# Attention of an encoder layer: the order of scores, values, and the end of a query group

**Profile.** The page is one execution under the profiler, slowest core; times in us unless marked ns, Lnnn a source line. Parts: engine busy times, 40 slices in busy tenths (PEclk is TensorE's granted clock), DMA queues, the critical chain, the costliest instruction groups (busy, mean ns, idle before and its releaser), DMA issues.

```text
span 1941.8 us, 31846 instructions; the slowest of 8 cores (1924.9 to 1941.8 us)
## 1 busy us (share of the span) xinstructions
PE 1788.0 (92%) x11676; PEld 916.0 (47%) x11676; DVE 752.0 (39%) x1658; ACT 639.9 (33%) x1165; POOL 207.9 (11%) x291
## 2 busy tenths in 40 slices
PE   6899999999999898988888899877999999999997
PEld 3454445554354364455655534423344444555555
DVE  3322232342328978433766353133422123222233
ACT  3222211211222233686867534153211121111222
POOL 1112000110018012010110000000011200011000
PEclk8999999999999988698988999988999999999999
DMA  7677705553028334765765322153047870355222
GB/s 167 103 118 98 108 1 130 67 66 45 1 33 213 60 101 114 138 89 114 112 106 108 66 44 44 28 103 44 1 55 91 106 107 0 44 66 66 44 87 88
DMA packets 189283, 153.98 MB, mean 79 GB/s; under 512 B 15762, under 2 KB 173580, under 8 KB 188092
## 3 DMA queue, kind: packets, MB, share of 16 engines
q0 software_dynamic: 152896, 91.93, 35.6%
q1 hardware_dynamic: 36236, 60.01, 10.2%
HBM read 209.57 MB, written 33.51 MB: 125 GB/s over the span
## 4 chain that ended last, share of the span: by engine, by line
PE 76%; DVE 7%; ACT 6%; issue 4%; DMA 3%; POOL 2%; SPq 1%; DVEq 0%; ACTq 0%; POOLq 0%
PE pp L742 17%; PE pp L713 16%; PE pp L706 16%; PE pp L1914 6%; PE pp L2356 3%; PE pp L2823 3%; PE pp L2295 2%; ACT sq L572 2%; PE pp L884 2%; POOL s5et L1357 1%; ACT P L2426 1%; PE pp L600 1%; PE pp L1831 1%; PE pp L2274 1%; DVE s5yt L1798 1%
## 5 line engine op out<-in xcount | busy, mean ns | idle before, releaser
L706 PE MATMUL pp<-xn,wg 128*128 128x512 bf16 (+1 forms) x1760 | 363.0, 348 | 7.0 <-DVE xn L608 4.5
L713 PE MATMUL pp<-xn,wu 128*128 128x512 bf16 (+1 forms) x1760 | 362.3, 349 | 1.4 <-DMA wu<-w_ffn_gu 1.4
L742 PE MATMUL pp<-h,wd 128*128 128x512 bf16 (+1 forms) x1760 | 335.3, 352 | 5.5 <-DVE h L811 3.9
L811 DVE TENSOR_TENSOR h<-pp,sg 128x512 bf16<-128x512 f32 (+1 forms) x220 | 134.6, 612 | 486.8 <-PE pp L713 458.4
L767 ACT ACTIVATE sg<-pp 128x512 bf16<-128x512 f32 (+1 forms) x220 | 117.2, 533 | 490.3 <-PE pp L706 486.6
L742 PEld LDWEIGHTS pp<-h,wd 128*128 128x128 bf16 x1760 | 159.2, 99 | 174.5 <-issue 17.2
L706 PEld LDWEIGHTS pp<-xn,wg 128*128 128x128 bf16 x1760 | 159.2, 98 | 174.2 <-issue 12.8
L713 PEld LDWEIGHTS pp<-xn,wu 128*128 128x128 bf16 x1760 | 159.9, 98 | 169.4 <-issue 5.2
L2426 ACT ACTIVATE P<-pp,kb 128x768 bf16<-128x768 f32 (+2 forms) x204 | 162.5, 828 | 44.4 <-PE pp L2295 32.1
L830 DVE SCALAR_TENSOR_TENSOR hT<-pp,hT 128x512 f32<-128x512 f32 (+1 forms) x80 | 48.5, 610 | 241.5 <-PE pp L742 241.5
L665 POOL DMA_DIRECT2D wg<-w_ffn_gu x44 | 39.1, 888 | 871.4 <-PE pp L713 787.7
(11 more groups left out here) (333 smaller groups left out, 1855.1 us busy)
## 6 DMA issues: line engine op xcount, KB each, us to landing
wg<-w_ffn_gu POOLq DMA_DIRECT2D x44, 512.0 KB, 6.6
wu<-w_ffn_gu POOLq DMA_DIRECT2D x44, 512.0 KB, 8.6
hT<-hsc SPq DMA_DIRECT2D x8, 1088.0 KB, 7.0
xstg<-xp SPq DMA_DIRECT2D x16, 512.0 KB, 5.9
ktok<-ck POOLq DMA_DIRECT2D x16, 512.0 KB, 8.0
vtc<-cv POOLq DMA_DIRECT2D x16, 512.0 KB, 6.7
yp<-yst SPq DMA_DIRECT2D x16, 512.0 KB, 2.6
wd<-w_ffn_d POOLq DMA_DIRECT2D x22, 256.0 KB, 11.3
```

What stands on the lines that cost most here:

```text
L706: m = e.matmul(pg[:, 0:w], lhsT=gv[:, kc, j * 128:(j + 1) * 128], rhs=self.fm(self.xn, kc, c0 - s0, c1 - s0, nc_), start=kc == 0, stop=kc ...
L713: m = e.matmul(pu[:, 0:w], lhsT=uv[:, kc, j * 128:(j + 1) * 128], rhs=self.fm(self.xn, kc, c0 - s0, c1 - s0, nc_), start=kc == 0, stop=kc ...
L742: m = e.matmul(pt[:, 0:w], lhsT=wv[:, hc, o * 128:(o + 1) * 128], rhs=self.fm(self.h1, hc, c0 - s0, c1 - s0, nc_), start=hc == 0, stop=hc ...
L811: e.tensor_tensor(out=self.fm(self.h1, hc, c0 - s0, c1 - s0, s1 - s0), in0=self.ps[2 * r + 1][:, 0:w], in1=self.sg[r][:, 0:w], op=ALU.mult ...
```

**Old kernel.**

| | before |
|---|---|
| median of 3 runs | 1943.12 us (1941.70 to 1944.61) |
| time of the profiled execution | 1943.34 us |
| span of its slowest core | 1941.8 us |
| TensorE busy | 1788.0 us (92%) |
| VectorE busy | 752.0 us (39%) |
| ScalarE busy | 639.9 us (33%) |
| prompt exponentials, first and last start | 802.7 to 1088.3 us |

**Computes.**

```python
def diff_attend(q, k, v, qpos, kpos, lam, mask):        # 4 heads, two maps m of 64 channels each
    s = jnp.einsum('bqhme,bkhme->bhmqk', q, kk) * (HEAD_DIM ** -0.5)
    s = s - alibi_slopes()[None, :, None, None, None] * dist
    if mask is not None:
        s = jnp.where(mask, s, -jnp.inf)                # prompt: chunks of 64 positions, causal
    p = jax.nn.softmax(s, axis=-1)
    w = p[:, :, 0] - lam * p[:, :, 1]
    return jnp.einsum('bhqk,bkhv->bqhv', w, v)
...
def subln(o, g_subln, lam_init):
    return rmsnorm(o, g_subln) * (1.0 - lam_init)
...
    hp = ffn_half(xp, g_ffn1, w_ffn1_gu, w_ffn1_d)
    up, qp, kp, vp = mix_inputs(hp, g_mix, w_in)
    yp_ssm, rep, imp = s5_mixer(up, zero_state, zero_state, *ssm)
    yp_att = diff_attn_prompt(qp, kp, vp, lam, lam_init, g_subln)
    hp = hp + merge_groups(yp_ssm, yp_att, w_out)
    hp = hp + cross_attend(hp, g_cross, w_cq, w_co, mkp, mvp)
    xp = ffn_half(hp, g_ffn2, w_ffn2_gu, w_ffn2_d)
...                                                     # the same for the sample frames, with caches
```

**Patch.** TensorE takes slots in twos: the scores of both, then the values due in both. The use of bank 7 that stood after the values of the first slot now stands after its scores. The product buffer nt becomes two, used in turn by groups; VectorE does the copies out of bank 7 ahead of a group's end, and the difference and squares of a group two slots after its products.

```diff
--- before.py
+++ after.py
@@ -252,7 +252,7 @@
         self.grow = at("grow", 50560, 128)
         self.k_zero = at("k_zero", 49536, 128, BF16)
         self.k_alq = at("k_alq", 49664, 768, BF16)
-        self.nt = at("nt", 25280, 768)
+        self.nt = [at("nt%d" % i, o, 768) for i, o in enumerate((25280, 43488))]
         self.od = [at("od%d" % i, o, 384) for i, o in enumerate((26048, 29768, 44736))]
         self.kb = at("kb", 26432, 64)
         self.alkw = at("alkw", 26496, 128, BF16)
@@ -2238,20 +2238,29 @@
         G["s_yd"].wait_ge(e, 31)
         G["d_kc"].wait_ge(e, "all")
         before = self.seven_uses = []
-        for n in range(N + self.STEPS):
+
+        def turn(n):
             use = seven.get(n)
-            if use and use[0] == "keys":
-                self.pe_keys(e, use[1], use[2], before)
-            if n < N:
-                self.pe_scores(e, n, order[n])
-            for k in values.get(n, []):
-                self.pe_values(e, k, order)
             if use and use[0] == "fold":
                 self.pe_sample_fold(e, use[1], before)
             if use and use[0] == "turn" and use[1:] != self.LAST:
                 self.pe_attn_turn(e, use[1], use[2], before)
-            if n == glu:
-                self.pe_s5_glu(e)
+
+        for n0 in range(0, N + self.STEPS, 2):
+            for n in (n0, n0 + 1):
+                use = seven.get(n)
+                if use and use[0] == "keys":
+                    self.pe_keys(e, use[1], use[2], before)
+                if n < N:
+                    self.pe_scores(e, n, order[n])
+                if n == n0:
+                    turn(n)
+            for n in (n0, n0 + 1):
+                for k in values.get(n, []):
+                    self.pe_values(e, k, order)
+                if n == glu:
+                    self.pe_s5_glu(e)
+            turn(n0 + 1)
 
     def pe_seven(self, e, seven, sig, key):
 
@@ -2457,15 +2466,18 @@
             use = seven.get(n)
             if use and use[0] == "keys":
                 self.dve_keys(e, use[1], use[2], order)
-            for k in values.get(n, []):
-                self.dve_attn_end(e, k, order[k])
-            task = ends.get(n - 7)
-            if task and task[1] * 6 + task[2] != self.LAST[1]:
-                self.dve_prompt_y(e, task[1] * 6 + task[2])
             if use and use[0] == "fold":
                 self.dve_sample_fold(e, use[1])
             if use and use[0] == "turn" and use[1:] != self.LAST:
                 self.dve_attn_turn(e, use[1], use[2])
+            for k in values.get(n, []):
+                self.dve_attn_end(e, k, order[k])
+            task = ends.get(n - 2)
+            if task:
+                self.dve_prompt_end(e, task)
+            task = ends.get(n - 7)
+            if task and task[1] * 6 + task[2] != self.LAST[1]:
+                self.dve_prompt_y(e, task[1] * 6 + task[2])
             use = seven.get(n - 5)
             if use and use[0] == "fold":
                 self.dve_sample_y(e, use[1])
@@ -2502,7 +2514,6 @@
             if it[3] == a + m - 1:
                 if m > 1:
                     self.dve_prompt_bank(e, it, n, 1)
-                self.dve_prompt_end(e, it)
 
     def dve_prompt_bank(self, e, it, n, half):
 
@@ -2515,9 +2526,11 @@
         G["a_pv"].wait_ge(e, n)
         e.reciprocal(out=rc, in_=self.raw(pt, 0, 128, d, [[129, nu]])).then_inc(G["a_d"].sem, G["a_d"].up((k, half)))
         G["a_d"].wait_ge(e, (k, half))
-        if k >= 1:
-            G["a_ssq"].wait_ge(e, ("p", k - 1))
-        e.tensor_tensor(out=self.raw(self.nt, 0, 128, half * 384, [[128, nu], [1, 128]]), in0=self.raw(pt, 0, 128, v, [[129, nu], [1, 128]]),
+        if k >= 2:
+            G["a_ssq"].wait_ge(e, ("p", k - 2))
+        else:
+            G["d_sout"].wait_ge(e, 5)
+        e.tensor_tensor(out=self.raw(self.nt[k % 2], 0, 128, half * 384, [[128, nu], [1, 128]]), in0=self.raw(pt, 0, 128, v, [[129, nu], [1, 128]]),
                         in1=self.raw(self.rc[k % 2], 0, 128, 4 * half, [[1, nu], [0, 128]]), op=ALU.mult
                         ).then_inc(G["a_acc"].sem, G["a_acc"].up((k, half)))
 
@@ -2532,13 +2545,13 @@
         G["a_acc"].wait_ge(e, (k, 1))
         if k >= 3:
             G["a_y"].wait_ge(e, ("p", k - 3))
-        e.scalar_tensor_tensor(out=od[:, 0:128 * m].rearrange("p (q c) -> p q c", c=128), in0=self.raw(self.nt, 0, 128, 128, [[256, m], [1, 128]]),
-                               scalar=self.lam[:, 5:6], in1=self.raw(self.nt, 0, 128, 0, [[256, m], [1, 128]]), op0=ALU.mult, op1=ALU.add
+        e.scalar_tensor_tensor(out=od[:, 0:128 * m].rearrange("p (q c) -> p q c", c=128), in0=self.raw(self.nt[k % 2], 0, 128, 128, [[256, m], [1, 128]]),
+                               scalar=self.lam[:, 5:6], in1=self.raw(self.nt[k % 2], 0, 128, 0, [[256, m], [1, 128]]), op0=ALU.mult, op1=ALU.add
                                ).then_inc(G["a_d"].sem, G["a_d"].up((k, "od")))
         G["a_d"].wait_ge(e, (k, "od"))
         for r in range(m):
             o = od[:, r * 128:(r + 1) * 128]
-            x = e.scalar_tensor_tensor(out=self.nt[:, r * 128:(r + 1) * 128], in0=o, scalar=1.0, in1=o, op0=ALU.mult, op1=ALU.mult, accum_out=ssq[:, r:r + 1])
+            x = e.scalar_tensor_tensor(out=self.nt[k % 2][:, r * 128:(r + 1) * 128], in0=o, scalar=1.0, in1=o, op0=ALU.mult, op1=ALU.mult, accum_out=ssq[:, r:r + 1])
         x.then_inc(G["a_ssq"].sem, G["a_ssq"].up(("p", k)))
 
     def dve_prompt_y(self, e, k):
```

**Estimate beforehand.** In attention no engine is full; mostly TensorE's own order of work ends last, in places ScalarE or VectorE. 8 + 8 - 5 = 11 us less: 1932 us, between 1920 and 1944 us.

**Effect.** The edit hardly moved the run time (+0.19%).

| | before | changed |
|---|---|---|
| median of 15 runs | 1944.75 us | 1948.95 us |
| ratio to before | | 1.0019 (95%: 1.0010 to 1.0028) |
| time of the profiled execution | 1943.34 us | 1950.16 us |
| span of its slowest core | 1941.8 us | 1948.6 us |
| TensorE / VectorE / ScalarE busy | 1788.0 / 752.0 / 639.9 us | 1776.3 / 750.1 / 638.7 us |

The kernel became slower by 0.19%, about 3.7 us (0.0019 of 1944.75), where 1932 us was forecast. In some runs of every kernel one die ran slower; all ratios and their 95% intervals leave those runs out, the medians do not.

A forecast was written before the change was run, and what follows sets the result against it.

The forecast's parts named there:

- Shorter waits for VectorE, 8 us: TensorE in attention, before key transposes and values: of 12.5 us of waits for VectorE, 8 us counted as gone.
- VectorE copies the shared bank out first: Attention, before a group's end: copying early shortens TensorE's 6.7 us wait before key transposes; part of the 8 us.
- 120 alternations between scores and values fewer, 24 us of TensorE time, of which a third counts: TensorE's attention slots: 120 alternations go at about 0.2 us, 24 us; ScalarE's 0.9 us exponentials leave a third, 8 us.
- Lost slack before a transpose, 5 us back: Key or output transposes in attention: less slack before ScalarE runs dry, so 5 us is taken back.
- The other side: About 60 attention transposes each leave ScalarE dry 0.3 us more: 18 us, ending near 1945 us; slower given 0.15.

**Why the prediction was wrong.**

The forecast was 1932 us (8 us from fewer changes between scores and values, since TensorE takes slots in twos; 8 us from shorter waits of TensorE for VectorE, which copies the shared bank out first and does difference and squares later, into two product buffers; 5 us given back for lost slack); the kernel came out 0.19% slower than before, 1948.95 us. The main cause is a term that was in the diff and not in the sum: **the wait of the first two groups for the stores of the S5 states**, over whose tile the second product buffer was laid. Taken out of the changed kernel, the ratio went from 1.0019 to 0.9968, 10 us; put alone into the kernel before, it cost 12 us (1.0061). The profile had what was needed to see it: on core 3 of the profiled run before, the states were written at 804.1 us, the last of the stores was issued at 814.9, and they took 4.3 to 5.1 us to land, so none was down before 816.8 and the last not before 819.2; the products of the first group began at 807.9 us and those of the second at 812.2. The stores sit behind the S5 outputs and their reloads in SyncE's queue. From that profile (timeline; the last line is that of the tile s5ost):

```profile
803.78 0.36 ACT L1812 ACTIVATE s5ost<-pp 16x256 f32<-16x256 f32 x1
...
807.91 0.43 DVE L2520 TENSOR_TENSOR nt<-pp,rc 128x256 f32<-128x256 f32 x1
...
812.23 0.56 DVE L2520 TENSOR_TENSOR nt<-pp,rc 128x384 f32<-128x384 f32 x1 [0.17 <-DVE rc L2516]
...
814.42 0.88 SPq L1200 DMA_DIRECT2D ims<-s5ost  x2
...
DMA to landing us min/median/max: 4.3/4.8/5.1
```

Step by step:

- "Shorter waits for VectorE, 8 us": the direction was right and the size was little more than half. Difference and squares two slots later, with the second buffer, gain 14 us by themselves (ratio 0.9927). The waits of TensorE for VectorE in attention fell from 18.6 to 10.2 us (mean of 8 cores), which is the 8 us of the forecast. What was not counted is the clock: on the one core looked at, four of five waits of 2.1 to 3.5 us were followed at once by matmuls at 1.2 GHz, and over 825 to 1065 us the mean granted clock rose from 0.928 to 0.966 (mean of 8 cores). An estimate: that is about 35 us at half clock before and 16 with the late difference; eight transposes and the way to the next matmul took 0.94 us at half clock and 0.54 at full, so the 19 us fewer are worth up to 8 us. That the rest of the 14 us is the clock is argued from these numbers, and was not measured by itself.
- "VectorE copies the shared bank out first" was named as a cause of that gain. It is none: alone it gives 1.0007 (0.9993 to 1.0020).
- "120 alternations between scores and values fewer, 24 us of TensorE time, of which a third counts": this step and the next failed. A saving exists, but a smaller one: idle time of weight loads before prompt values fell from 32.1 us in 133 pieces to 18.9 in 76 (slowest cores, without and with the twos), 13 us. It did not reach the end, since waits elsewhere grew by more.
- "Lost slack before a transpose, 5 us back": far too small. With the twos ScalarE's idle time for TensorE grew from 37.0 to 45.4 us and TensorE's for the exponentials from 16.1 to 23.7 us (mean of 8 cores; both kernels without the wait for the stores and with VectorE's change). Net of the saved changes the twos cost 8 us (0.9968 against 0.9927, the latter from two runs) instead of the 3 us gain that the two steps together gave them. Put into the kernel before by themselves, with the copies of bank 7 that they need, they cost 9 us (1.0046). There are only two pairs of score banks, so a score cannot run ahead; a block of values, transposes and a wait for accumulators between the second score and the third makes ScalarE run dry (1.03 us in one such place, against 0.21 and 0.26 with one slot at a time), and the second score of a pair makes TensorE wait while its values are ready.
- "The other side", in which the slack costs 18 us and the kernel ends near 1945 us: for the twos this was close, 18 us lost against 8 won is 10, and 8 were measured. That 1945 lies near the measured time is luck all the same: the wait for the stores was not among its ways, and the 6 us that VectorE's change gained beyond the forecast offset a part of its 10.

Added one after the other the parts are -14 us (VectorE's change), +8 (twos), +10 (wait for the stores); that they end at the whole, +4, follows from how they were taken. The test is the three kernels with one part each: -14 (late difference, second buffer), +9 (twos) and +12 (wait) make +7 us, where 3.7 were measured. In ratios that is 1.0034 against 1.0019, within the intervals of the parts. The length of the attention stretch, first to last start of a prompt exponential, mean of 8 cores, says the same: 285.0 us before; 270.5 with VectorE's change alone; 277.8 with the twos added; 287.4 with the wait added. Each part alone changes it by -13.7, +7.6 and +10.2 us, together 289.1.

On the saved changes the Trainium skill, page "TensorEngine Tiling (Array Packing)", section "Key Properties", says that changing the tiling mode drains the engine. The trace agrees that a change costs: in the kernel before, at full clock, twelve values took 0.69 us from their start to that of 128-row transposes (core 3, 813.84 to 814.53) and 0.80 us to that of 64-row scores (core 7, 1056.20 to 1057.00).

**What to carry to other kernels.**

When a buffer is placed over another tile, look up in the trace when the last reader of that tile ends, a store's landing included, and ask whether the first users can take another buffer for once; here that was 10 us for two groups. On the engine that frees accumulators and shared banks, do first what another engine waits for and put work that only feeds a later step behind it: 14 us from work that was merely moved. Before batching work to save mode changes, look at whether the engine fed by the batch has buffers to live on meanwhile; here, with two pairs of score banks, the twos lost 8 us. (Whether more banks would turn that round was not run.)

**What the runs showed of the hardware.**

- Six stores of a 16-row tile on SyncE's queue, mostly 0.4 us each to issue, landed 3.4 to 6.0 us after their issue (all cores of the kernels before and after; medians 3.7 to 4.8 us). The DMA engines were busy then: their mean share over 808 to 822 us on core 3 was 1.01 before and 0.84 after. The Trainium skill, page "DMA: Bandwidth & Descriptors", section "Anatomy of one DMA — SWDGE (gpsimd) path", gives a fixed cost of about 2.0 us for a DMA of the GpSimd path. These stores went by SyncE's queue and took about twice that; for them the measurement decides.
- On core 7 of the kernel before, TensorE waited 3.45, 2.08, 2.16, 2.67 and 2.66 us between 900 and 1050 us. After four of the five the granted clock over the next 2 us was 0.50 (eight transposes, which came first after the 3.45 and the 2.16 us, took 1.01 us instead of 0.61); after the wait of 2.67 us it was 0.90. After a wait of 1.82 us in the kernel with the late difference the eight took 0.61 us; the clock fell there too, but later (1.00 over 913 to 914 us, 0.50 over 915 to 918).
- During the 8.7 us standstill and around it (808 to 822 us) the clock was 0.62, where the kernel before had 0.90 on the same core.
